# A wait on an earlier landing ahead of each late load of w_down

## The edit

From the fifth tile of w_down on, SyncE waits, before it issues tile `i`, until tile `i - 2` has landed in full. At most two tiles are then under way from there on. The waits on the ring stay, and so do all transfers, their sizes, their order and their places.

```diff
@@ -318,6 +318,9 @@
                 if kind == "uz" and i >= JOINED:
 
                     continue
+                if kind == "d" and i >= 4:
+
+                    wait_landed(sp, "d", i - 2)
                 place, src = raw(kind, i), source(kind, i)
                 if kind == "q" or (kind, i) == ("d", FT - 1):
                     place = place.rearrange("p (k n) -> p k n", k=2)
```

## The computation

```python
D_MODEL, SEQ, D_FF = 1024, 512, 2816
def reference(x, ...):
    h = rms_norm(x, norm_mix[l])
    q, k, v, u, z = split(h @ w_in[l])
    y_b = moba_attention(q, k, v, rel_bias)
    y_a = chunked_gmlp(u, z, ...)
    y = concatenate([rms_norm(y_b, ...), rms_norm(y_a, ...)])
    x = x + y @ w_out[l]
    h = rms_norm(x, norm_ffn[l])
    x = x + (silu(h @ w_gate[l]) * (h @ w_up[l])) @ w_down[l]   # w_down: 2816 x 1024
    return rms_norm(x, norm_final)
```

## Baseline

| what | value |
|---|---|
| median of 3 runs | 172.09 us (171.96 to 172.44) |
| the profiled execution: its time, its span | 172.39 us, 170.6 us |
| spans of the eight cores | 167.8 (core 6) to 170.6 us (cores 0 and 4) |
| HBM read | 51.74 MB, 305 GB/s over the span |
| busy share: TensorE, VectorE, ScalarE | 90%, 33%, 30% |
| issues of w_down by SyncE, core 4 | 113.1 to 131.0 us |
| core 4: TensorE's run of five w_down tiles without a wait | 151.19 to 160.05 us |
| core 4: starts of the last two w_down tiles | 160.75 and 163.24 us |

### One profiled run, no edit

One profiled execution on the slowest core, in us unless ns is written; L12 is line 12 of the kernel. 1 busy time (PEld: TensorE's weight loads), 2 busy tenths in 40 slices (PEclk: granted clock), 3 DMA queues, 4 the chain that ended last, 5 costly groups with the idle time before them and its releaser, 6 DMA issues.

```text
span 170.6 us, 2285 instructions; the slowest of 8 cores (167.8 to 170.6 us)
## 1 busy us (share of the span) xinstructions
PE 154.2 (90%) x900; PEld 94.5 (55%) x900; DVE 56.1 (33%) x106; ACT 50.9 (30%) x83; POOL 36.5 (21%) x58
## 2 busy tenths in 40 slices
PE   0499999999999999997699999999999998999870
PEld 0356888888888723484496643333333334666440
DVE  3660177656867246629723130000000021000021
ACT  3461247744576171445924020000000032110020
POOL 2460076446752594000101101000000000000001
PEclk9999999999999999999855999999999999999998
DMA  4999999999999999999999999999999999999502
GB/s 133 229 306 338 321 345 319 329 332 276 315 337 300 320 336 337 333 335 331 351 333 322 318 346 333 343 317 343 343 331 356 346 338 334 346 334 359 193 5 61
DMA packets 10995, 52.15 MB, mean 306 GB/s; under 512 B 1849, under 2 KB 1894, under 8 KB 7656
## 3 DMA queue, kind: packets, MB, share of 16 engines
q1 hardware_dynamic: 10668, 51.83, 91.9%
q10 hardware_dynamic: 316, 0.17, 0.3%
HBM read 51.74 MB, written 0.26 MB: 305 GB/s over the span
## 4 chain that ended last, share of the span: by engine, by line
PE 52%; issue 37%; ACT 3%; DMA 3%; DVE 2%; POOLq 0%; POOL 0%; SPq 0%
PE ps L742 9%; PE ps L743 9%; PE ps L744 9%; PE ps L917 5%; PE ps L810 4%; DMA land<-in_w_in 3%; PE ps L901 2%; PE ps L767 2%; PE ps L963 1%; PE ps L756 1%; PE ps L773 1%; PE ps L927 1%; PE ps L842 1%; PE ps L759 1%; PE ps L875 1%
## 5 line engine op out<-in xcount | busy, mean ns | idle before, releaser
L963 PE MATMUL ps<-land,h 128*64 128x512 f32 (+1 forms) x192 | 38.2, 558 | 0.0
L963 PEld LDWEIGHTS ps<-land,h 128*64 128x64 f32 x192 | 13.6, 137 | 23.6 <-issue 23.6
L1013 PE MATMUL ps<-land,bias 128*64 128x256 f32 x176 | 20.1, 382 | 1.9 <-DMA land<-in_w_down 1.2
L1013 PEld LDWEIGHTS ps<-land,bias 128*64 128x64 f32 x176 | 12.2, 137 | 8.9 <-DMA land<-in_w_down 2.2
L381 POOL CAST hz<-h 128x128 fp32r<-128x128 f32 x16 | 10.2, 664 | 20.6 <-DVE h L569 20.6
L418 POOL TENSOR_TENSOR small<-small 128x1 f32<-128x1 f32 x1 | 0.5, 548 | 59.8 <-DVE small L732 59.8
L721 DVE SCALAR_TENSOR_TENSOR v<-ps,small,kT 128x512 f32<-128x512 f32 (+1 forms) x3 | 2.1, 706 | 34.0 <-PE ps L963 34.0
L742 PE MATMUL ps<-w_hi,h 128*128 128x512 f32 x32 | 13.3, 415 | 0.0
L743 PE MATMUL ps<-w_lo,h 128*128 128x512 f32 x32 | 13.0, 407 | 0.0
L534 ACT ACTIVATE kT<-ps,small 128x512 f32<-128x512 f32 (+1 forms) x3 | 2.0, 652 | 37.0 <-PE ps L963 37.0
L744 PE MATMUL ps<-w_hi,h 128*128 128x512 f32 x32 | 12.9, 405 | 0.0
(11 more groups left out here) (150 smaller groups left out, 229.5 us busy)
## 6 DMA issues: line engine op xcount, KB each, us to landing
land<-in_w_gate SPq DMA_DIRECT2D x8, 1408.0 KB, 15.8
land<-in_w_up SPq DMA_DIRECT2D x8, 1408.0 KB, 16.6
land<-in_w_down SPq DMA_DIRECT2D x11, 1024.0 KB, 25.6
land<-in_w_in SPq DMA_DIRECT2D x6, 1024.0 KB, 17.3
land<-in_w_out SPq DMA_DIRECT2D x8, 512.0 KB, 13.9
land<-in_w_in SPq DMA_DIRECT2D x7, 512.0 KB, 16.5
land<-in_xT SPq DMA_DIRECT2D x8, 256.0 KB, 12.7
land<-in_w_in SPq DMA_DIRECT2D x2, 256.0 KB, 4.9
```

The source lines that it names most:

```text
L963: last = pe.matmul(ps[s * OWN:(s + 1) * OWN, bank + j, 0:n], h2[:, k % 4, k // 4, :], raw(kind, k)[:, s * HALF_FF + c0:s * HALF_FF + c0 + ...
L1013: last = pe.matmul(ps[n * OWN:(n + 1) * OWN, OUT_BANK[q], 0:256], actT[:, f, s * OWN:(s + 1) * OWN], raw("d", c)[:, at:at + 256], start=Fa ...
```

## Forecast, written ahead of the run

The prediction took the landing of w_down to bound the kernel's end. Of up to 3.3 us of engine lag, core 4 could use 1.6; roughly half, 0.8 us, off 172.1 gave 171.3 us, range 169.9 to 173.0.

## Measured

Run time went up by 1.9%.

| | before | with the wait |
|---|---|---|
| median | 172.12 us (6 runs) | 175.68 us (6 runs, 174.88 to 176.55) |
| ratio, 95% interval | | 1.0187 [1.0156, 1.0218] |
| the profiled execution: its time, its span | 172.39, 170.6 us | 176.55, 174.8 us |
| spans of the cores | 167.8 to 170.6 us | 171.0 to 174.8 us |

The change makes the kernel 3.6 us slower, where 0.8 us less was forecast. All medians, ranges and ratios here, those of the experiments too, leave out disturbed executions, in which the cores of one die ran longer at a lower granted clock; in one experiment (the wait in w_gate) most were disturbed, so its time is not used, and of its profiled execution only the cores 4 to 7 are.

What follows compares the result with a forecast made beforehand.

Steps and rivals of the forecast that it cites:

- The bound: End of the kernel: the landing of w_down, not its multiplication, sets the time; last tiles start 3.4, 3.6, 2.5 us apart.
- The lag of single engines: Last w_down tile: some of 16 DMA engines lag by about 3.3 us; core 4 can use 1.6, 0.8 us counted on.
- Only leaders idle: Waits in w_down: fixed round trip below 2.4 us, slowest engine still has 2.5 to 3.6 us, so it should not run dry.
- The bound on the round trip: From a landing to the next tile's first byte: fixed part below 2.4 us, a 128 KB store's time from issue to landing.
- The laggards get more of it: Waits in w_down: leaders pause and, if bandwidth is shared, the laggards get more of it; no separate size given.
- The other side: w_down: seven near-lockstep steps lose 0.2 to 0.3 us each, giving 173.7 us; chance of slower by over 0.3%: 0.26.

Runs made afterwards that it cites:

- the early wait: Kernel before, plus one wait in w_gate: SyncE issues the eleventh tile of w_gate and w_up only once the ninth has landed; its time is not used.
- the third chip: The chip of the last three experiments, where the kernel before was run unchanged for its trace: 171.51 us.

## Review

### Why the prediction was wrong

The main cause of the 3.6 us is that the queue of loads is drained at the fifth tile of w_down and then kept two tiles deep. As means over the cores, that costs 1.8 us in a pause and 2.5 us in a lower rate afterwards, and returns 1.4 us, as the DMA engines end closer together: the last landing comes 2.8 us later, and 3.3 us later on the core where it is last. Waiting once, ahead of the fifth tile alone, cost 1.3% [1.0105, 1.0154] on one chip and 1.5% [1.0084, 1.021] on another, of the 1.9% that all seven waits cost. (The two medians stand 1.0207 apart, inside the interval of the 1.9%, [1.0156, 1.0218].) The same waits with three tiles under way instead of two cost nothing (ratio 0.9976 [0.994, 1.0011]).

**The bound: right.** The prediction had the landing of w_down as what sets the end. TensorE's last tile began on core 0 at 166.55 instead of 163.18 us (+3.4), and the core's span grew by 3.3 us.

**The lag of single engines: there, and the wait takes it back.** It said that some of the 16 DMA engines end about 3.3 us behind, and that the wait would hold the leaders; it counted on 0.8 us from that. Before, the last engine was 3.6 us behind the first at the last tile and 2.2 us behind the middle one; with the wait it was 0.8 us behind the middle. That returned 1.4 us.

**"Only leaders idle": the step that failed.** The prediction took the round trip as below 2.4 us, set it against the 2.5 to 3.6 us that the slowest engine still has in the tile between, and counted the idle leaders as free. The bound on the round trip held: with one tile under way the first packet came 0.93 to 2.27 us after the issue (median 0.99). But the other engines had no work in that time. When SyncE issued the fifth tile (138.01 us, a mean over the cores), 5.5 of the 16 engines had ended the fourth, and 1 us later 11; the middle one ended it at 138.32 us. Core 0 was among the worst. There the third tile landed at 138.8 us, SyncE issued the fifth at 138.88, and nine of the 16 engines had ended the fourth. Windows of 1 us, DMA share and GB/s at the end:

```profile
137.00:138.00 1.00, 1.00 (x12) 0.66 (x10) 0.00 (x0) 0.00 (x0) 0.00 (x0) 1.00 0.69 262
138.00:139.00 1.00, 1.00 (x14) 0.64 (x12) 0.00 (x0) 0.00 (x0) 0.00 (x0) 1.00 0.39 164
139.00:140.00 1.00, 1.00 (x10) 0.61 (x6) 0.00 (x0) 0.00 (x0) 0.00 (x0) 1.00 0.17 74
140.00:141.00 1.00, 1.00 (x11) 0.66 (x11) 0.00 (x0) 0.60 (x1) 0.00 (x0) 1.00 0.10 41
141.00:142.00 1.00, 1.00 (x14) 0.64 (x12) 0.00 (x0) 0.00 (x0) 0.00 (x0) 1.00 0.81 156
```

The middle engine lost 1.8 us at this tile, as a mean over the cores, more than the 1.4 us that the smaller lag gave back. Idle leaders are not free when most engines are leaders: a pause longer than their lead delays all of them.

**"The laggards get more of it": right, but for one tile.** On core 0 the slowest landings of the third and the fourth tile were 2.4 us apart with the change (138.8 and 141.2 us) and 3.0 us before (138.4 and 141.4 us). That is 0.6 us, once; the slowest engines then waited for the round trip as well.

**The rate afterwards: not in the sum at all.** The prediction kept 327 GB/s. After the pause the middle landings were 3.50 us apart instead of 3.07, over six steps +2.5 us. With one wait and the rest of the queue full, the same stretch lost 1.2 us (3.21 against 3.02 apart, on one chip), so about half of the 2.5 us comes with the pause, and the other half, 1.3 us, with the further waits; that split compares two chips. The engines were recorded as busy almost all the time in either kernel (0.97 from 148 to 158 us with the seven waits, 0.99 before), and a packet took longer: 426 ns instead of 383, as the mean of the 8 KB packets from 148 to 155 us. In the changed kernel and with one wait, the engines ended a tile within 1 to 2 us of each other; before the change it was 3.8 us. That alone isn't the cause. With the fifth tile split into six transfers they ended within 1.5 us of each other after a longer pause, and w_down came at 338 GB/s. A pause in w_gate left 1.5 to 2 us of spread at the rate of the kernel before (327 and 326 GB/s). Both attempts to set the engines apart, by splitting the fifth tile and by small transfers ahead of it, failed to do so. What makes the packets slower stays open.

On this the Trainium skill, in "DMA: Bandwidth & Descriptors", "Latency and other measured facts", has a row on HBM row pitch: copies ran at 207 GB/s with a pitch of 512 KiB and at 103 GB/s with 4 MiB, and it infers, unverified as it says itself, that streams in lockstep fall on the same HBM channels. A tile of w_down lies in one piece in HBM, in rows of 8 KB, so this is not the case measured there, and no run here shows such a collision.

**The other side: right in its sign, not in its mechanism.** As the strongest way to a slower kernel it named 0.2 to 0.3 us lost in each of seven steps of near lockstep, since the slowest engine is another one in each tile, and 173.7 us; the range ended at 173.0 us. The six steps from the fifth tile on did lose 0.42 us each, but the step before them lost 1.8 us. With three tiles under way SyncE still waited for the slowest engine of every tile, and nothing was lost; with one wait alone nothing was held in step later, and most of the loss stayed.

**TensorE's clock: not foreseen, a small part.** On core 1 of the changed kernel, and on no other core, the last tile took 3.63 us, after an idle time of 2.57:

```profile
161.12 1.95 PE L1016 MATMUL ps<-land,bias 128*64 128x256 f32 x16 [1.02 <-DMA land<-in_w_down]
165.63 3.63 PE L1016 MATMUL ps<-land,bias 128*64 128x256 f32 x16 [2.57 <-DMA land<-in_w_down]
```

and the window shows the clock at 0.66 of its 2.4 GHz, a mean of the levels 2.4 and 1.2 GHz:

```profile
165.00:170.00 5.00, 4.11 (x20) 2.13 (x20) 0.61 (x2) 0.95 (x4) 0.00 (x0) 0.66 0.00 2
```

That cost core 1, the slowest, 1.7 us at its end. Core 0, with the clock back up for its last tile, had a span only 0.9 us shorter (173.9 against 174.8 us), so the clock can have cost this execution about 0.9 us. Its share of the median wasn't isolated.

### What to carry to other kernels

Where transfers bound a kernel, count how much work stands in the queue of every engine, not of the slowest one: after the landing that released the next transfer, 1.0 to 2.3 us passed here until its first packet, and the engines ahead had only what was left of the tile in hand. Two tiles of 3.1 us under way were too few here, three were enough. Even one moment in which a deep queue drains can cost more than it evens out, so a bound on the transfers under way should be tried with its depth as a parameter, and only where the spread at the end is larger than the pause.

### What the runs showed of the hardware

- From the issue of a 1 MB load into an empty queue to its first packet: 0.93 to 2.27 us, median 0.99, over 56 loads with one tile under way (core 3's first: issued at 142.33 us, 0 GB/s until 144). From the end of its last packet to its landing: 0.27 to 0.49 us. The Trainium skill gives roughly 2 us of fixed cost for a transfer, in "DMA: Bandwidth & Descriptors", "Anatomy of one DMA — SWDGE (gpsimd) path", and puts most of it at the end, in the receipt of the last write. That is measured on another issuing path; here the larger part, 1.14 of 1.49 us on average, lies ahead of the first packet.
- A core can move more than its usual 340 GB/s when its neighbour pauses: 418 GB/s in 146 to 147 us on core 3 with one tile under way, while core 2 moved nothing, and 372 GB/s on core 4 from 98 to 104 us in the run with the early wait, while core 5 moved 280. The Trainium skill's "HBM Reference", "Specifications (TRN2)", has about 716 GB/s shared by the two cores of a domain. If cores 0 and 1 are such a pair, their sum over the ten microseconds from 148 to 158 us of the kernel before on the third chip, 330 + 344 = 674 GB/s, was somewhat below it.
- Small transfers are dear for the engine that issues them: each of five loads of 8 or 4 rows of 8 KB held SyncE for about 0.6 us, and the 1 MB load behind them was issued 3.0 us later. Their 256 KB would have taken 0.8 us at 340 GB/s.
- Five float32 matmuls of 128x256 with 128 columns of weights took 2.43 us, 0.49 us each. Eight with 64 columns took 1.95 us, 0.24 us each.
